# A two-layer decoder trunk on eight cores: pool map folded into w_pa, first loads in sequence, squares added by fours, mask totals in bfloat16

## The diff under test

It has four parts. (1) The loads at the start wait for one another: stream A's input goes over two queues, with the constants and the first weight block; B's input and the second weight block wait for A's input; the halo and two more weight blocks wait for B's input. The first stage of the first round is put in another order (A's two u halves, B's norm, B's two u halves with the halo's norm, then A's and B's first z half). (2) In the first round the program multiplies the scaled pool map into w_pa (`fold`: 32 matmuls per layer, into the weight buffers) and stores the product in device memory; `pa_half` then takes the pooled values directly, and the second round loads the product, in bfloat16, in place of pool_w and w_pa. `pm_stage` is gone from all eight passes (a pass is one tile in one layer). (3) In the norms before and after the MLP four squares are added ahead of the matmul, so two matmuls are left of four. (4) The totals of the masked w_s are two bfloat16 matmuls (value and remainder) in place of one in float32.

```diff
+GRP = {V_POSTMIX: 2, V_PREFFN: 4, V_POSTFFN: 4}
+GRP_PRE = (1, 1)
+GRP_PLE = (1, 1)
...
+    wfold = nc.dram_tensor("wfold", [L, 2, 128, BLK], BF16, kind="Internal").ap()
...
-        stream = [(l, j) for _ in range(NTILE // 2) for l in range(L) for j in range(NBLK)]
+        stream = [(st, l, j) for st in range(NTILE // 2) for l in range(L) for j in range(NBLK)
+                  if st == 0 or j != SHORT_POOLW]
...
+            if st > 0 and j in (SHORT_POOLW + 1, SHORT_POOLW + 2):
+                h = j - SHORT_POOLW - 1
+                P.dma("pool", "w%d" % b, lambda e: e.dma_start(out=WB[:, b, :], in_=wfold[l, h]), 0.9 * n,
+                      reads=list(behind) + [rFD[l][h]], writes=[rW[b]])
...
+        def load_first():
+            for d in range(4):
+                P.dma("sp" if d % 2 == 0 else "act", "f%d" % d, lambda e, d=d: e.dma_start(
+                    out=SA.X[:, 2 * d:2 * d + 2, :], in_=xT[:, 2 * d:2 * d + 2, HALO - 16:HALO + TT]), 1750.0,
+                    writes=SA.rX[2 * d:2 * d + 2])
+            P.dma("sp", "cst", lambda e: e.dma_start(out=CPACK[:], in_=cpack_d), 700.0, writes=[rC])
+            w_issue()
+            load_x(SB, 1, SA.rX)
+            w_issue(SA.rX)
+            P.dma("sp", "xh", lambda e: e.dma_start(out=XH, in_=xT[:, :, 0:HALO]), 2000.0, reads=SB.rX, writes=rXH)
+            for _ in range(NWBUF - 2):
+                w_issue(SB.rX)
...
-        def load_first():
-            for d in range(4):
-                P.dma("sp", "f%d" % d, lambda e, d=d: e.dma_start(
-                    out=SA.X[:, 2 * d:2 * d + 2, :], in_=xT[:, 2 * d:2 * d + 2, HALO - 16:HALO + TT]), 2000.0,
-                    writes=SA.rX[2 * d:2 * d + 2])
-            P.dma("sp", "xh", lambda e: e.dma_start(out=XH, in_=xT[:, :, 0:HALO]), 2000.0, writes=rXH)
-            w_issue(SA.rX[4:6])
-            load_x(SB, 1)
-            for _ in range(NWBUF - 1):
-                w_issue(rXH)
...
+            P.op("dve", dve_ns(1024, False), lambda e: e.tensor_tensor(out=low, in0=wsf, in1=WSB[:], op=ALU.subtract),
+                 reads=rwsf + [rWSB], writes=rlow)
...
-                P.group([lambda e, bk=bk, hh=hh: e.matmul(
-                    PS[:, bk[0], :], ONEF[:], wsf[:, hh * 512:(hh + 1) * 512], start=True, stop=True)],
-                    4 * 512 * NS_COL, reads=[rOne] + rwsf, writes=[rPS[bk[0]]])
+                P.group([lambda e, bk=bk, hh=hh, part=part, i=i: e.matmul(
+                    PS[:, bk[0], :], ONEB[:], part[:, hh * 512:(hh + 1) * 512], start=(i == 0), stop=(i == 1))
+                    for i, part in enumerate((WSB[:], low))],
...
+                i = dc % grp
+                at = (2 + i) if grp == 2 else (1, 2, 3, 2)[i]
+                t, rt = part(at)
+                P.op("act", act_ns(b - a, psum), lambda e: e.activation(out=sv(t, cbl), in_=src, func=AF.Square),
+                     reads=reads, writes=rt + list(rp))
                 if i:
+                    s0, rs0 = part(2 if grp == 2 else 1)
+                    if i == grp - 1:
+                        out, ro = self.sq(dc // grp, a, b), self.rsq(dc // grp)
+                    else:
+                        out, ro = s0, rs0
+                    P.op("dve", dve_ns(b - a, False), lambda e: e.tensor_tensor(out=out, in0=s0, in1=t, op=ALU.add),
+                         reads=rt + rs0, writes=ro)
...
-            def pm_stage(self, b4):
...
-                yield from self.fm(blk, self.h, self.rh, 8, evac, perk=(half == 0))
+                yield from self.fm(blk, lambda k, c0, c1: S.u(1, k, c0, c1),
+                                   lambda k: [S.rU[1][k], rFB[half][k // 2]], 8, evac, perk=(half == 0))
...
+        def fold(l, bp, bs):
+
+            for i in range(8):
+                w = WB[:, bp, i * 256:(i + 1) * 256]
+                P.op("dve", dve_ns(256, False, 2), lambda e, w=w, i=i: e.tensor_scalar(
+                    out=w, in0=w, scalar1=cv(l, V_PSCALE, i), scalar2=None, op0=ALU.mult),
+                    reads=[rW[bp], rC], writes=[rW[bp]])
+            for half in range(2):
+                b = bs[half]
+                for g in range(4):
+                    bk = banks(2) if psn[0] < 7 else banks(2)
+                    for cc in range(2):
+                        fns = [lambda e, dc=dc, cc=cc, g=g, b=b, bk=bk: e.matmul(
+                            PS[:, bk[cc], :], WB[:, bp, (g * 2 + dc) * 256 + cc * 128:(g * 2 + dc) * 256 + cc * 128 + 128],
+                            WB[:, b, (g * 2 + dc) * 512:(g * 2 + dc + 1) * 512], start=(dc == 0), stop=(dc == 1))
+                            for dc in range(2)]
+                        P.group(fns, 2 * 512 * NS_COL, reads=[rW[bp], rW[b], rFB[half][g]], writes=[rPS[bk[cc]]])
+                    for cc in range(2):
+                        k = g * 2 + cc
+                        out = WB[:, b, k * 512:(k + 1) * 512]
+                        if cc:
+                            P.op("act", act_ns(512, True), lambda e, out=out, bk=bk: e.activation(
+                                out=out, in_=PS[:, bk[1], :], func=AF.Copy), reads=[rPS[bk[1]]], writes=[rFB[half][g]])
+                        else:
+                            P.op("dve", dve_ns(512, True), lambda e, out=out, bk=bk: e.tensor_copy(
+                                out=out, in_=PS[:, bk[0], :]), reads=[rPS[bk[0]]], writes=[rFB[half][g]])
+                P.dma("sp", "fo%d%d" % (l, half), lambda e, half=half, b=b: e.dma_start(out=wfold[l, half], in_=WB[:, b, :]), 4000.0,
+                      reads=rFB[half] + [rW[b]], writes=[rFD[l][half]])
...
+                if prev is None:
+                    bs = w_take(3)
+                    run([A.u_half(bs[0], 0), A.u_half(bs[1], 1)])
+                    B.premix_squares()
+                    B.premix_norm()
+                    run([B.u_half(bs[0], 0), B.u_half(bs[1], 1)], [(2, first.halo_norm)])
+                    run([A.z_half(bs[2], 0)])
+                    sgu_setup2(l)
+                    run([B.z_half(bs[2], 0)])
...
-                both(3, lambda T, w: [T.gb_half(w[0], 1), T.pm_stage(w[1]), T.pa_half(w[2], 0)])
-                both(2, lambda T, w: [T.pa_half(w[0], 1), T.pb_half(w[1], 0)])
+                if st == 0:
+                    bs = w_take(4)
+                    run([A.gb_half(bs[0], 1)])
+                    fold(l, bs[1], bs[2:])
+                    run([B.gb_half(bs[0], 1)])
+                    w_done(B.S)
+                    bs = bs[2:]
+                else:
+                    bs = w_take(1)
+                    run([A.gb_half(bs[0], 1)])
+                    run([B.gb_half(bs[0], 1)])
+                    bs = w_take(2)
+                run([A.pa_half(bs[0], 0), A.pa_half(bs[1], 1)])
+                run([B.pa_half(bs[0], 0), B.pa_half(bs[1], 1)])
+                both(1, lambda T, w: [T.pb_half(w[0], 0)])
```

More of the change, by code:

```diff
@@ L251, in _forward @@
             left -= 1
-            if k in self.FREE:
+            if k in self.FREE and o.inc == 16:
+                pools[k].remove(o)
+                free[k] = t + 100.0
+                dma_free = max(t + 1500.0, dma_free) + o.ns
+                o.end = dma_free + 500.0
+            elif k in self.FREE:
                 pools[k].remove(o)
@@ L362, in build_nc @@
         PS = es.enter_context(nc.psum_tensor("PS", [128, 8, 512], F32))
-        for key in Prog.ENG + ("cst", "bv", "ws", "bs", "xh", "f0", "f1", "f2", "f3") + tuple("w%d" % i for i in range(NWBUF)):
+        for key in Prog.ENG + ("cst", "fo00", "fo01", "fo10", "fo11", "bv", "ws", "bs", "xh", "f0", "f1", "f2", "f3") + tuple("w%d" % i for i in range(NWBUF)):
             P.add_sem(key, es.enter_context(nc.semaphore("s_" + key)))
@@ L474, in sv @@
             return ap if len(cbl) == 1 else ap.rearrange("p (b w) -> p b w", b=2)
-        stream = [(l, j) for _ in range(NTILE // 2) for l in range(L) for j in range(NBLK)]
+        stream = [(st, l, j) for st in range(NTILE // 2) for l in range(L) for j in range(NBLK)
+                  if st == 0 or j != SHORT_POOLW]
+        rFD = [R(2) for _ in range(L)]
+        rFB = [R(4), R(4)]
         wstate = {"issued": 0, "cons": 0}
@@ L482, in w_issue @@
                 return
-            l, j = stream[i]
+            st, l, j = stream[i]
             b = i % NWBUF
             n = 2048 if j in SHORT_BLKS else BLK
+            if st > 0 and j in (SHORT_POOLW + 1, SHORT_POOLW + 2):
+                h = j - SHORT_POOLW - 1
+                P.dma("pool", "w%d" % b, lambda e: e.dma_start(out=WB[:, b, :], in_=wfold[l, h]), 0.9 * n,
+                      reads=list(behind) + [rFD[l][h]], writes=[rW[b]])
+                wstate["issued"] += 1
+                return
             P.dma("pool", "w%d" % b,
@@ L497, in cv, with load_x @@
             return CV[:, col:col + 1]
-        P.dma("sp", "cst", lambda e: e.dma_start(out=CPACK[:], in_=cpack_d), 700.0, writes=[rC])
+        def load_first():
[10 more added lines that the diff above has]
+                w_issue(SB.rX)
```

(80 more changed lines are left out.)

2 lines of the change are left out of this document (removed).

## The computation

```python
def pool_mixer(z, pool_w, pool_scale):          # windows 2, 4, 8, 16, one per group of 256 channels
    ...
    pooled = (jnp.stack(outs, axis=2) - zf).astype(z.dtype)      # (B, S, 4, 256)
    mixed = jnp.einsum('bsgc,gcd->bsgd', pooled, pool_w)
    return mixed.reshape(B, S, POOL_WIDTH) * pool_scale
...
    h = rmsnorm(x, pre_mix_g[i])
    proj = h @ w_in[i] + b_in[i]                                  # 1024 -> 5120
    ...
    ya = pool_mixer(z, pool_w[i], pool_scale[i]) @ w_pa[i]        # 1024 -> 1024
    yb = sgu_mixer(u, v, sgu_ln_g[i], sgu_ln_b[i], sgu_w_s[i], sgu_b_s[i]) @ w_pb[i]
    merged = gates[:, :, 0] * ya + gates[:, :, 1] * yb
    x = x + rmsnorm(merged @ w_o[i], post_mix_g[i])
    h = rmsnorm(x, pre_ffn_g[i])
    f = jnp.square(jax.nn.relu(h @ w_ff1[i])) @ w_ff2[i]
    x = x + rmsnorm(f, post_ffn_g[i])
```

## The kernel as it stood

| | before |
|---|---|
| median of 3 runs | 2158.65 us (2158.42 to 2159.39) |
| profiled execution: its time, its span on the slowest core | 2157.07 us, 2155.4 us |
| TensorE (PE) busy | 2067.8 us, 96% |
| VectorE (DVE) busy | 1077.9 us, 50% |
| ScalarE (ACT) busy | 848.2 us, 39% |
| mean granted TensorE clock, by core | 0.987 to 0.990 |
| weight block WB<-wst, issue to landing, median | 9.4 us |
| chain that ended last: PE, ACT, DMA | 94%, 2%, 2% |

### Profiler output for the unedited kernel

How to read it: one execution, slowest core, us unless ns; L and a number is a source line. 1 busy time by engine, 2 the same in 40 slices (tenths; PEclk the granted TensorE clock), 3 DMA queues, 4 the chain that set the end, 5 groups by cost and what they waited for, 6 DMA issues and landing times.

```text
span 2155.4 us, 30220 instructions; the slowest of 8 cores (2151.4 to 2155.4 us)
## 1 busy us (share of the span) xinstructions
PE 2067.8 (96%) x10710; PEld 1033.1 (48%) x10710; DVE 1077.9 (50%) x1703; ACT 848.2 (39%) x1344; POOL 82.1 (4%) x156
## 2 busy tenths in 40 slices
PE   2999999999899999999999999999999999999996
PEld 1546667676544444444434444444444344444442
DVE  2438565312673857430475565741166385653127
ACT  2345154312755306421374531731166451543125
POOL 0000000000000000000000000000000000000000
PEclk8999999999999999999999999999999999999998
DMA  8234444434443353454576353554343354445342
GB/s 190 43 49 77 74 84 69 71 67 69 86 78 63 59 98 59 71 96 76 110 171 161 63 87 59 90 94 77 60 81 67 60 88 75 83 69 91 55 80 79
DMA packets 36327, 176.84 MB, mean 82 GB/s; under 512 B 3282, under 2 KB 6482, under 8 KB 18770
## 3 DMA queue, kind: packets, MB, share of 16 engines
q0 software_dynamic: 22912, 148.92, 39.9%
q1 hardware_dynamic: 13268, 25.98, 3.7%
HBM read 315.40 MB, written 8.39 MB: 150 GB/s over the span
## 4 chain that ended last, share of the span: by engine, by line
PE 94%; ACT 2%; DMA 2%; issue 1%; DVE 1%; SPq 0%; DVEq 0%; ACTq 0%
PE PS L690 82%; PE PS L808 6%; PE PS L593 2%; DMA XB<-xT 2%; PE PS L912 1%; PE PS L812 1%; PE PS L1119 1%; PE PS L895 1%; ACT L1109 0%; PE PS L565 0%; ACT TMP L1109 0%; DVE XB L1006 0%; ACT U1B L649 0%; ACT U56B L751 0%; ACT U2A L835 0%
## 5 line engine op out<-in xcount | busy, mean ns | idle before, releaser
L690 PE MATMUL PS<-U0A,WB 128*128 128x512 bf16 (+2 forms) x2944 | 529.1, 339 | 46.8 <-ACT U3A L847 22.6
L690 PE MATMUL PS<-U0B,WB 128*128 128x512 bf16 x2304 | 507.1, 379 | 0.4 <-ACT U56B L751 0.4
L690 PEld LDWEIGHTS PS<-U0A,WB 128*128 128x128 bf16 x2944 | 289.7, 99 | 269.1 <-issue 58.2
L690 PEld LDWEIGHTS PS<-U0B,WB 128*128 128x128 bf16 x2304 | 223.9, 98 | 264.3 <-issue 1.4
L1036 ACT ACTIVATE TMP<-PS 128x512 f32<-128x512 f32 (+1 forms) x256 | 150.7, 599 | 238.4 <-PE PS L690 232.4
L633 ACT ACTIVATE U1A<-PS 128x512 f32<-128x512 f32 (+1 forms) x64 | 36.9, 599 | 389.9 <-PE PS L690 386.9
L487 POOL DMA_DIRECT2D WB<-wst x144 | 76.3, 530 | 2009.8 <-PE PS L690 1564.7
L690 PE MATMUL PS<-U2A,WB 128*128 128x512 bf16 (+1 forms) x640 | 121.0, 338 | 0.2 <-DVE U3A L1125 0.2
L690 PE MATMUL PS<-U2B,WB 128*128 128x512 bf16 x512 | 119.6, 379 | 0.0
L690 PE MATMUL PS<-U3A,WB 128*128 128x512 bf16 (+1 forms) x640 | 118.2, 338 | 0.0
L690 PE MATMUL PS<-U3B,WB 128*128 128x512 bf16 x512 | 117.7, 379 | 0.0
(11 more groups left out here) (186 smaller groups left out, 2335.0 us busy)
## 6 DMA issues: line engine op xcount, KB each, us to landing
WB<-wst POOLq DMA_DIRECT2D x136, 1024.0 KB, 9.4
XB<-xT SPq DMA_DIRECT2D x2, 2048.0 KB, 26.1
WB<-wst POOLq DMA_DIRECT2D x8, 512.0 KB, 5.3
outT<-XA SPq DMA_DIRECT2D x16, 256.0 KB, 2.8
outT<-XB SPq DMA_DIRECT2D x16, 256.0 KB, 5.8
XA<-xT SPq DMA_DIRECT2D x4, 528.0 KB, 8.8
U2A<-wsT SPq DMA_DIRECT2D x4, 512.0 KB, 5.3
BF<-bsbc SPq DMA_DIRECT2D x4, 512.0 KB, 6.2
```

Of the source, the lines that this page charges most:

```text
L690: return lambda e: e.matmul(PS[:, bk, 0:w], WB[:, b, k * kstride + fi * 128: k * kstride + (fi + 1) * 128], rhs(k, c0, c0 + w), start=(k = ...
```

## Expected

The prediction took TensorE, busy in 96% of the span, to bound the kernel. From 2158.65 us it took 25.8 for net matmuls, added 4 for new waits and took 22 for the start: about 2115 us, range 2098 to 2135 us.

## Timing with the edit

New time over old: 0.9827, so faster.

The changed kernel takes 2121.12 us, the median of 4 runs (2120.42 to 2123.11), against 2158.53 us before (4 runs): 37.4 us less, a ratio of 0.9827 with a 95% interval of 0.981 to 0.9844. It was forecast to be faster, with 2115 us as the likeliest time. In the profiled execution (2123.11 us) the span of the slowest core is 2121.5 us; the eight cores lie between 2112.9 and 2121.5 us, wider apart than before (2151.4 to 2155.4). Some executions, here and in the experiments, were disturbed and ran some per cent longer; every time given is of undisturbed ones.

What follows compares the result with a forecast made beforehand.

Steps and rivals of the forecast that it cites:

- TensorE sets the time, so matmuls taken out count nearly in full: Whole kernel: TensorE is busy in 96% of the span, so removed matmuls come off almost in full, except near the start.
- the pool product: Dense part: removing the separate pool product takes off 29.3 us of matmuls that waited for almost nothing.
- the fold: Dense part: multiplying the pool map into w_pa adds 64 matmuls, 13.8 us.
- new waits: Dense part: about 4 us added, for w_pa's second half arriving late and the longer way to a norm's matmul.
- the fear that it would arrive before the second half of w_pa: At the fold: w_pa's second half lands 9.4 us after its request, about when the fold reaches it.
- Two matmuls fewer in each of two norms, 6.9 us: MLP's two norms, eight passes: two matmuls fewer each, 32 x 0.215 = 6.9 us off.
- The start, -22 us: Start: loads in sequence and the halo's norm moved remove 31.0 us of waits, less about 9 us new wait.
- B's input was to land 10 to 15 us sooner: Start: with loads in sequence, B's input lands some 10 to 15 us before its former 47.84 us.
- a wait on the second weight block: Start: a new wait of about 9 us, since this block now starts behind A's input.
- the 8.4 us for the halo's norm: Start: TensorE's 8.4 us wait for the halo's norm goes, as that norm moves under B's products.
- the loads' sequence for the cause: Start: sequenced loads start A's first product early and land B's input sooner, whose squares hold ScalarE's queue.
- Mask totals, -3.4 us: Mask totals: bfloat16 matmuls take 0.86 us per setup against 1.72 in float32, giving back 3.4 us over four setups.

## Looking back

### Why the prediction was right, and 6 us below the measured time

The main cause of the measured 37.4 us, in two parts. At the start, TensorE no longer waits about 20 us for a gelu of tile A that stood behind tile B's squares in ScalarE's queue, while those waited for B's input: putting the old start back alone costs 15.1 us, putting only the old loads back costs 17.6 us. In the dense part, the separate pool product is gone at the price of one fold per layer: putting it back alone costs 11.5 us. About 7 us more come from the MLP's norms, by the stages of the two traces; this part was not run alone. That makes 33 us (36 us when the two variants are set against the kernel before on their own chip); the rest is not assigned by any run. The forecast's terms miss by more (3.4 us on the mask totals, 4 to 7 us on the start) than its sum does; that the unassigned gain makes up for part of it is luck.

**TensorE sets the time, so matmuls taken out count nearly in full: right.** The forecast took 29.3 us off for the pool product, put 13.8 on for the fold and 4 for new waits here and in the norms, 11.5 net; with the pool product put back the kernel took 11.5 us more. That the two agree so closely is luck, since the terms behind the sum were off against each other. The pool product's busy time counts the tails of matmuls that overlap with the next ones, and the stage that it left became 6.9 us shorter in each layer of the second round, which makes 27.6 us for four such stages if the first round's are alike. The fold took 7.07 us per layer, and TensorE never stood still before it; the fear that it would arrive before the second half of w_pa had no ground in this trace. New waits of about the size allowed did come, elsewhere: on core 3 TensorE waits 31.5 us in all between 110 and 2130 us of the span, against 26.4 us before.

**Two matmuls fewer in each of two norms, 6.9 us: right, by the stages.** The stages with these norms are 6.6 us shorter in all on the core with the highest mean clock (0.993). The longer way from the last square to the norm's matmul costs little: TensorE waits 2.4 us for sums of squares, where it waited 1.6 us.

**The start, -22 us: the mechanism held, the size was too large by 4 to 7 us.** B's input was to land 10 to 15 us sooner and free ScalarE's queue; on core 7 it lands at 37.4 us in place of 48.1, on cores 0 and 3 at 34.7 in place of 47.8 and 47.6. The slowest core's first product with the v weights (the v stage) begins 20.5 us sooner (17.6 to 22.9 us core for core), but of the total only 15.1 us (old start put back) to 17.6 us (old loads put back) remain.

Two terms inside were wrong. The forecast set 9 us for a wait on the second weight block; there is none, A's first 128 matmuls run without a break from 27.15 to 43.44 us. And it counted the 8.4 us for the halo's norm as lost time, so that A's first product would start early. That wait hid another: the first weight block, issued at 12.7 us, landed only at 27.2 us. With the halo's norm moved but the old loads put back, TensorE waited 11.8 us for this block instead. In the changed kernel the block lands at 19.0 us, but A's own input lands later. These are pieces of the chain of waits of the changed kernel (start us, us, what):

```profile
1.58 18.97 DMA XA<-xT
...
27.15 16.29 PE PS L725 x128
43.44 1.74 PE PS L617 x8
```

The last piece of A's input takes 18.97 us. TensorE waits 20.6 us for A's squares, where it was 11.7 us, and A's first product starts at 27.15 us on this core, the slowest, where it was 27.30; on the others it starts 2.0 to 3.3 us sooner. So the start is hardly an earlier start: it is the same start without the stop behind it. The first weight block and the constants now run beside A's input, and its four pieces come from two queues; which of the two delays it, no run shows. The second queue brought nothing in sooner: on this core the pieces took a median of 13.9 us from SyncE's queue and 15.0 us from ScalarE's, where the four from SyncE's alone took 9.7 us before. The Trainium skill, DMA: Bandwidth & Descriptors, section "Issuing engines are not separate DMA queues", says that transfers issued from different engines run on the same 16 DMA engines and interleave; the trace agrees in so far as two queues were no faster than one (13.9 and 15.0 us against 9.7).

The forecast also had no term for TensorE's clock at the start. Of the 20.5 us, 15.6 are waits of TensorE (44.6 us in all up to the v stage in the kernel before, 29.0 us in the changed one, each on its slowest core). Most of the rest goes with the granted clock, 0.83 from 40 to 60 us in place of 0.50; no run prices this by itself.

The forecast also took the loads' sequence for the cause, and that is half of it. With the old loads, but A's gelus kept ahead of B's squares in ScalarE's queue, the kernel took 2125.9 us although B's input landed as late as before, against 2138.7 us with the squares ahead; with the new loads, but two of B's squares ahead of A's gelus, it took 2126.6 us. Either remedy alone brings some 12 us, both together 17.6. The queue's order was not written by anyone: it comes out of the program's own model, which the change fed with a later start and another estimate for the load. The Trainium skill, PSUM — Partial Sum Buffer, section "Engine vs sequencer instructions", calls ScalarE's queue a strict FIFO; the trace agrees: with the old loads put back, 64 of A's matmuls were done at 37.6 us, and ScalarE stood in front of B's squares until 49.06 us before it took the first gelu of A.

**Mask totals, -3.4 us: the step that failed.** The forecast took the matmuls' price off in full. The matmuls do shrink from 1.72 to 0.87 us per setup, as counted, but with the float32 form put back the kernel took 2120.90 and 2120.68 us, the same as the change within 1 us. In the three stages that hold three of the four setups, TensorE waits 2.0 us more on core 3 with the bfloat16 form (20.9 against 18.9 us), of 2.6 us saved: it reaches the next products sooner and finds B's norm or ScalarE not ready. Whether the subtract that the bfloat16 form adds on VectorE (1.22 us per setup, just ahead of the next layer's norm) has a part in these waits is not shown.

**The rest of the miss** lies behind the start and goes with the granted clock. From the first v product to the end the slowest core takes 2038.3 us in the changed kernel and 2032.8 us in the one with the old start, both as profiled. The cores of one run part by up to 3.2 us in a single stage, without a difference in work: from the first embedding to the next v product core 7, the slowest, takes 95.3 us, core 3, the fastest, 92.1 us. Four stretches in that stage, busy time of each engine (columns: the stretch, its length, busy us and instructions of PE, PEld, DVE, ACT and POOL, then TensorE's granted clock, the DMA share and GB/s), first of core 7, then of core 3 at the same places in the program:

```profile
532.40:536.00 3.60, 3.60 (x20) 2.54 (x18) 3.60 (x5) 2.44 (x5) 0.00 (x0) 0.53 0.18 36
574.00:581.00 7.00, 6.69 (x18) 2.45 (x19) 4.82 (x8) 0.21 (x2) 0.00 (x0) 0.55 0.97 146
```

```profile
526.00:531.00 5.00, 4.69 (x42) 3.86 (x41) 4.95 (x6) 3.63 (x7) 0.00 (x0) 1.00 0.35 70
566.00:573.00 7.00, 5.47 (x20) 2.19 (x21) 5.53 (x8) 1.77 (x4) 0.00 (x0) 0.76 1.06 204
```

The second stretch of each follows a wait of 4.3 us for the norm of the next layer. Both cores then run at a granted clock that falls to half (1.2 GHz): core 7 through nearly the whole stretch (0.55), core 3 for half of it (0.76). The first stretch follows waits of 0.5 and 1.7 us, and there only core 7 (with cores 0 and 6) falls to half. The same 32 matmuls show what that costs (start us, us), core 7 and then core 3:

```profile
531.94 5.43 PE L725 MATMUL PS<-U2A,WB 128*128 128x264 bf16 x32 [0.31 <-DVE U3A L1132]
```

```profile
526.82 3.76 PE L725 MATMUL PS<-U2A,WB 128*128 128x264 bf16 x32 [0.31 <-DVE U3A L1132]
```

These 1.7 us, and 1.6 us in the second stretch (6.4 us on core 7 and 4.8 us on core 3 from the norm's first product to the same place), make up the 3.2 us. The slowest of eight cores sets the time, so the longer dips are paid. The profiled execution is also the longest of the four (2123.11 us against 2120.42 to 2121.15 us), and its cores 4 to 7 were granted 0.81 of the clock for some short stretches, on core 7 for 6.5 us from 1840.4 us, where TensorE did not wait at all. How much of this the other executions paid, no trace shows.

### What to carry to other kernels

A load that lands late costs most where an instruction that waits for it stands ahead of others in an in-order queue: look first at what stands behind it, since reordering the queue can bring as much as reordering the transfers. Where a program orders its own instructions by a model, an estimate in that model is part of the kernel, and a wrong one costs real time. Matmuls taken out of a stream with no idle time come off at their issue spacing, not at their busy time; a saving of under 1 us beside a wait need not come off at all.

### What was not expected of the hardware

A wait of some 4 us after hundreds of microseconds of dense matmuls was enough for the granted clock to fall to half (1.2 GHz). It did so on all eight cores of the kernel before and of the changed one, in each of the three stages from the embedding to the next v product, behind waits of 4.1 to 4.7 us for the norm. It did not fall for the same time on all of them: in the stretches above one core was granted 0.55 and the other 0.76. On three cores of the changed kernel waits of 0.5 and 1.7 us were enough (0.53 on core 7); no core of the kernel before has that dip, and whether the sums of four squares, which add the wait of 0.5 us, bring it on was not tried. In the first 60 us the clock follows the stop: from 40 to 60 us it was 0.50 in the kernel before, whose TensorE had stood for 20.4 us, and 0.83 in the changed one, which waited 3.9 us there.

The spread of the cores at the end of the start grew little: 99.1 to 103.7 us before (4.6 us), 78.0 to 83.2 us after (5.2 us). At the end of the span it is 8.6 us in place of 4.0. Of these 8.6 us between cores 3 and 7, 5.2 are there when the v stage begins, and 3.4 come later, where the dips lie.
